# Decoder-trunk step: attention over the query blocks in ascending instead of descending order

## The edit

The list of steps starts with block 0 (128 keys) and ends with block 7 (1024 keys); before it was the other way round. Within a block the pairs of heads keep their order. The sample work keeps its step numbers, so it now stands beside other blocks.

```diff
-STEPS = [(b, i) for b in reversed(range(NB)) for i in range(N_HEADS // 2)]
+STEPS = [(b, i) for b in range(NB) for i in range(N_HEADS // 2)]
```

## The program it belongs to

```python
def sparse_attend(q, kg, vg, valid):
    logits = jnp.einsum('bqhd,bqkhd->bqhk', q, kg).astype(jnp.float32) * HEAD_DIM ** -0.5
    logits = jnp.where(valid[:, :, None, :], logits, -jnp.inf)
    p = jax.nn.softmax(logits, axis=-1)
    return jnp.einsum('bqhk,bqkhd->bqhd', p.astype(vg.dtype), vg)

def block(args):
    qb, qib, wib, t0 = args
    q_pos = t0 + jnp.arange(Q_BLOCK)
    idx, valid = select_keys(index_scores(qib, wib, ki), q_pos, t, k_top)
    return sparse_attend(qb, gather_rows(k, idx), gather_rows(v, idx), valid)

out = lax.map(block, (to_blocks(q), to_blocks(qi), to_blocks(wi), jnp.arange(nb) * Q_BLOCK))
```

## Baseline

| | |
|---|---|
| median of 3 runs | 2688.73 us |
| profiled execution | 2692.92 us, span 2691.1 us |
| TensorE busy | 2508.3 us (93%) |
| VectorE busy | 1236.1 us (46%) |
| ScalarE busy | 615.9 us (23%) |
| GpSimd busy | 817.8 us (30%) |
| mean granted TensorE clock | 0.957 |
| attention, from its first product to barrier 2 | 1309 to 1499 us |

### Its profile

The page is one execution under the profiler, slowest core; times in us unless marked ns, Lnnn a source line. Parts: engine busy times, 40 slices in busy tenths (PEclk is TensorE's granted clock), DMA queues, the critical chain, the costliest instruction groups (busy, mean ns, idle before and its releaser), DMA issues.

```text
span 2691.1 us, 40325 instructions
## 1 busy us (share of the span) xinstructions
PE 2508.3 (93%) x16075; PEld 2362.6 (88%) x16075; DVE 1236.1 (46%) x2893; ACT 615.9 (23%) x1081; POOL 817.8 (30%) x487
## 2 busy tenths in 40 slices
PE   7999999999999989999889448899999999999997
PEld 6999999999996789999655336899999999999996
DVE  4122222222254889999755684354522222222226
ACT  5211111111023332323354303212311111111102
POOL 2322222222233113999100000423542222222210
PEclk9999999999998999999898667899999999999999
DMA  4211111111013224553322210622021111111101
GB/s 126 63 48 48 48 48 47 48 47 47 17 44 103 71 71 150 170 167 123 119 107 82 65 18 3 220 79 79 17 79 48 48 47 48 47 47 48 32 1 64
DMA packets 183643, 187.37 MB, mean 70 GB/s; under 512 B 18613, under 2 KB 164265, under 8 KB 180890
## 3 DMA queue, kind: packets, MB, share of 16 engines
q1 hardware_dynamic: 159242, 130.79, 16.2%
q0 software_dynamic: 2944, 35.65, 3.6%
q10 hardware_dynamic: 21312, 18.80, 2.1%
HBM read 158.00 MB, written 25.78 MB: 68 GB/s over the span
## 4 chain that ended last, share of the span: by engine, by line
PE 73%; DVE 13%; issue 9%; ACT 3%; POOL 1%; DMA 1%; DVEq 0%; ACTq 0%; SPq 0%; POOLq 0%
PE ps L308 37%; PE ps L330 18%; PE ps L2032 3%; PE ps L2018 3%; PE ps L723 2%; DVE x_T L934 2%; PE ps L1043 1%; PE ps L1031 1%; PE ps L1762 1%; DVE selection_moves L922 1%; PE ps L806 1%; DVE x_T L1779 1%; PE ps L78 1%; ACT probs L1121 1%; DVE chunk_states L1779 1%
## 5 line engine op out<-in xcount | busy, mean ns | idle before, releaser
L308 PE MATMUL ps<-normed_split,f_weights_split 128*128 128x344 f32 x6336 | 1007.6, 321 | 0.6 <-DVE normed_split L2179 0.6
L308 PEld LDWEIGHTS ps<-normed_split,f_weights_split 128*128 128x128 f32 x6336 | 1001.1, 188 | 1.2 <-issue 1.0
L330 PE MATMUL ps<-f_hidden_split,f_down_split 128*128 128x344 f32 x3168 | 517.5, 322 | 1.4 <-DVE x_T L382 1.4
L330 PEld LDWEIGHTS ps<-f_hidden_split,f_down_split 128*128 128x128 f32 x3168 | 500.6, 188 | 10.5 <-DVE x_T L382 3.1
L368 DVE TENSOR_TENSOR scaled<-squares,ps 128x344 f32<-128x344 f32 x132 | 67.7, 513 | 839.1 <-PE ps L308 836.7
L723 PE MATMUL ps<-normed_split,in_weights_split 128*128 128x344 f32 (+1 forms) x2520 | 408.9, 323 | 11.8 <-POOL in_weights_split L698 7.9
L268 POOL TENSOR_TENSOR f_hidden_split<-scaled,f_hidden_split 128x344 fp32r<-128x344 f32 x132 | 122.9, 931 | 970.1 <-DVE f_hidden_split L371 970.1
L723 PEld LDWEIGHTS ps<-normed_split,in_weights_split 128*128 128x128 f32 (+1 forms) x2520 | 399.5, 188 | 18.6 <-issue 9.9
L382 DVE SCALAR_TENSOR_TENSOR x_T<-ps,x_T 128x344 f32<-128x344 f32 x528 | 272.5, 516 | 221.1 <-PE ps L330 220.9
L219 ACT ACTIVATE squares<-ps 128x344 f32<-128x344 f32 x132 | 60.3, 458 | 1078.6 <-PE ps L308 1078.4
L261 POOL TENSOR_TENSOR f_weights_split<-f_weights_raw,f_weights_split 128x1024 fp32r<-128x1024 f32 x86 | 204.6, 2402 | 45.6 <-ACT f_weights_split L211 45.6
(11 more groups left out here) (317 smaller groups left out, 2242.9 us busy)
## 6 DMA issues: line engine op xcount, KB each, us to landing
f_down_raw<-in_w_down SPq DMA_DIRECT2D x44, 512.0 KB, 3.4
f_weights_raw<-in_w_gate SPq DMA_DIRECT2D x43, 512.0 KB, 3.9
f_weights_raw<-in_w_up SPq DMA_DIRECT2D x43, 512.0 KB, 4.1
in_weights_raw<-in_w_in SPq DMA_DIRECT2D x34, 512.0 KB, 4.0
gates_T<-projected ACTq DMA_DIRECT2D x16, 516.0 KB, 4.4
gates<-gates_T SPq DMA_DIRECT2D x16, 516.0 KB, 4.4
x_meanwhile<-x_T SPq DMA_DIRECT2D x1, 4128.0 KB, 12.1
x_T<-x_meanwhile SPq DMA_DIRECT2D x1, 4128.0 KB, 18.4
```

The source lines that it names most:

```text
L308: mm = nc.tensor.matmul(m.ps[:, NCH * half + j % NCH, :CH], m.wh[:, 2 * (f % 2) + half, a, k * P:(k + 1) * P], m.xn[:, k, b, cols(c)], sta ...
L330: mm = nc.tensor.matmul(m.ps[:, 6 + n % 2, :CH], m.dh[:, slot, a, o * P:(o + 1) * P], m.hh[:, slot, b, cols(c)], start=(e == 0 and t == 0) ...
```

## On the chip

Run time stayed within half a per cent, up by 0.32%.

The changed kernel takes 2697.39 us (median of 13 runs, 2684.53 to 2705.06) against 2688.96 us before (13 runs, 2678.49 to 2693.42). The ratio is 1.0032 with a 95% interval of 1.0017 to 1.0047: slower by 0.3%, some 8.4 us. The two profiled executions do not show it in their spans, 2691.1 us before and 2689.3 us after: the one after (2691.38 us) was the second quickest of its 13 runs, the one before (2692.92 us) lay above its median.

The account below looks back on a forecast made before the run. It took attention, between two barriers on one core, to pass its order's effects straight into the end. Terms +7 (front), -7 (back clock), +5 (drain), -3 (column sums), +6 (low clock) gave +8, shaded to +6: 2695 us, range 2682 to 2711.

Parts of the forecast that it names:

- The front: Start of attention: 40 us up to the first sample value product, 22 us exposed waiting against 15 us excess before; 7 us lost.
- the first product with the values: Third step of attention: the core reaches it after some 5 us and stands until about 14 us, awaiting the value load.
- the second reduction across partitions in the samples' softmax: Front of attention: took 5.1 us from issue to its reader, hidden by large steps before, exposed with small ones.
- two hidden things: Front of attention: the first seven large steps hid the value load, 13.6 us to landing, and the sample softmax.
- The drain: End of attention: the work after the last step grows by about 5 us with large steps last.
- -7 us for large steps where small ones had run at a clock of 0.72: Back of attention: nine small steps lost some 7 us to the clock; large steps keep TensorE busy, so that loss shrinks.
- -3 us for the column sums: Column sums in attention: may gain 3 us because busier steps stand ahead of them.
- +6 us for the first value products and small steps behind the stall: Attention behind the front's stall: these run at a low clock and lose about 6 us.
- +8 us, shaded to +6: Whole kernel: all terms sum to +8 us, lowered to +6 for measurement noise around the median.

## Afterwards

### Why the prediction was right, and which of its terms were not

**The main cause.** Attention runs between two barriers, in steps whose size is set by the block of queries: 128 keys in block 0, 1024 in block 7. Beside the steps runs the work of the 8 samples: a softmax that needs small rows (the samples' queries, new keys and new values) and a round trip of their new keys' logits through memory, then products with their values (sample value products), then column sums. With small steps in front, the load of the prompt's values and the transfers behind it in SyncE's queue are no longer hidden. TensorE waited 11.3 us for its first product with the values and VectorE 12.9 us for the small rows; up to the first sample value product TensorE was idle for 24.4 us instead of 13.0. With blocks 7 and 6 put back in front and all others ascending, that idle time was 12.9 us again and the kernel took 2686.31 us, not told apart from before; with only blocks 0 and 1 in front and the rest descending it took 2697.97 us, the full slowdown. With the ascending order kept, the small rows loaded first and all values but those of the first key block loaded last, attention fell from 196.5 to 182.7 us and the kernel took 2684.52 us, not told apart from before (ratio 0.9993, 0.9980 to 1.0005).

Of the 8.4 us between the medians, 6.5 are in attention in the one pair of profiles. The rest is not located. The granted clock averaged over all runs is 0.9545 after (13 runs) and 0.9575 before (33 runs), while the two profiled executions have 0.955 and 0.957; whether the rest is time at the low clock elsewhere stays open.

**The forecast.** It said 2695 us in a range of 2682 to 2711, with 0.46 for no change beyond 0.3% and 0.42 for slower; measured were 2697.39 us, a ratio of 1.0032 (1.0017 to 1.0047). The result lies at the line between these two outcomes, and the interval does not decide between them.

**The front: right in kind and nearly in size.** The prediction put the stretch up to the first sample value product at 40 us; it took 41.7. It let the first product with the values stand until about 14 us after the barrier, from the load's 13.6 us in the kernel before; it stood until 18.5. The price taken was that of a load that shared the DMA engines less. The small steps also release GpSimd's second load of a sample page sooner, 4.7 us after the barrier instead of 10.5, and the load of the values then took 18.4 us. A release that comes sooner is itself part of the change. On the other hand the second reduction across partitions in the samples' softmax was priced at 5.1 us from its issue to its reader; its reader ran after 2.7 us. The 5.1 us had been mostly VectorE's own work on a large step, and the 2.7 us are its work on a small one. The two errors offset each other in part, 4.5 us against 2.4, which is luck.

**What it did not see at the front.** It priced the load of the values and the softmax as two hidden things. They are tied by the queue: the small rows are issued behind the values, and the store of the new keys' logits uses the same queue. With the rows ahead of the values and the first key block's values awaited alone, both waits went (the remaining one was 2.2 us), and attention still took 192.6 us, since the 0.2 KB store then took 12.7 us behind 1792 KB. Only with that load issued behind the round trip did attention fall to 182.7 us.

**The drain: wrong as a cost of its own.** The prediction added 5 us for a longer drain, the work left once the last step's logits are out. The drain is longer, 14.2 us from the last product of logits to the barrier instead of 6.5, but small steps leave gaps of their own where large ones do not: the whole stretch behind the column sums left TensorE idle for 5.1 us after, 6.2 before. With blocks 7 and 6 in front and block 5 last it was 6.1.

**The low clock: right in sum, not term by term.** The three terms were -7 us for large steps where small ones had run at a clock of 0.72, -3 us for the column sums, and +6 us for the first value products and small steps behind the stall: -4 us together. TensorE's busy time in attention fell by 4.4 us. Taken apart as an estimate, by the prediction's own measure (a stretch's busy time times what its granted clock lacks to 1): behind the column sums it went from 7.2 us (25.6 us busy at 0.72) to 1.7 (55.9 us at 0.97), a gain of 5.5; in the column sums from 4.7 to 3.4, a gain of 1.3 (they took 10.2 us against 11.5); up to the first sample value product from 6.6 (41.5 us at 0.84) to 8.7 (17.3 us at 0.50), and between that and the column sums from 4.5 (89.5 us at 0.95) to 5.6 (80.3 us at 0.93), a loss of 3.2. The first sample value product itself took 5.4 us in both kernels (3.60 + 1.80), so nothing was lost in that one.

**The sum.** +8 us, shaded to +6, met a measured 8.4 us, of which one pair of profiles shows 6.5 in attention. The front was priced too low: +7 us, where TensorE's idle time up to the first sample value product grew by 11.4 us (9.2 us by the prediction's own count, the excess over 40 us of large and 18 us of small steps). The drain was priced too high: +5 us, where the idle time of the rest of attention fell by 0.5 us. That these two cancelled is luck; the clock terms, -4 us against -4.4, were right in sum.

### What to carry to other kernels

Behind a barrier, put the largest pieces of work first where something else has to land or go round by DMA: the size of the first steps is what hides it. Before such an order is changed, list everything that is issued on the same DMA queue as the first load; here a transfer of 0.2 KB behind 1792 KB took 12.7 us, and relieving the waits that the trace named brought the next one to the fore. A longer drain of large pieces at the end is to be compared with the gaps of the small ones that it replaces, by idle time of the whole stretch.

### What the runs showed of the hardware

- A store of 0.2 KB took 12.7 us with 1792 KB ahead of it in its queue and another engine's page loads in flight, 6.7 us with only the page loads in flight, and 2.5 us in the changed kernel, where all had landed. In the 6.7 us case the DMA engines moved 377 to 417 GB/s up to 1323 us and 139 GB/s in the next two, and the store landed at 1324.5. The Trainium skill, "DMA: Bandwidth & Descriptors", section "Queues, rings and completion order", says that each DMA engine consumes its ring in order, and that a semaphore increment lands only after every earlier write of that DMA engine, across its queues. The 12.7 us agree with the first, the 6.7 us with the second; no run here parts the page loads from other causes of the 6.7.
- Stages whose own work is the same in all kernels vary from one execution to the next by more than some of the differences judged here. The first product of attention came at 1307.2 to 1311.7 us in the seven profiles. From barrier 2 to the first product with the branch weights it took 201.9 us before, 202.3 with blocks 0 and 1 in front and the rest descending, and 199.9 in the descending order with the loads reordered; it took 197.6 us in the changed kernel, 197.2 with blocks 7 and 6 in front and the rest ascending, and 200.3 and 197.3 in the two ascending kernels with reordered loads. The three that end attention with small steps lie 3 us higher on average than the four that end it with large ones, but the ranges overlap, so seven single executions do not show whether the order reaches into this stage. Part of the difference is where the clock rises. Chain of the kernel before, and then of the changed one, at the same products:

```profile
1640.37 1.16 PE ps L1652 x8
1641.53 1.15 PE ps L1649 x4
1642.68 1.16 PE ps L1652 x8
```

```profile
1640.78 0.69 PE ps L1652 x8
1641.46 0.64 PE ps L1649 x4
1642.11 0.65 PE ps L1652 x8
```

  In the profile before these products stayed at 1.15 us throughout (granted clock 0.50 to 0.55, the lower level of 1.2 GHz); in the one after, the last eleven of these sixteen groups ran at 0.64 to 0.69 us. That stage gave back 4.3 us in the profiled execution. Another 1.9 us came ahead of attention (its first product at 1307.2 instead of 1309.1 us) and 2.0 us behind this stage, and together they hide the 6.5 us that attention lost. One profile of each kernel cannot judge a change of 0.3%; the stage that it touches can be read from them, and the time needs many runs.
